# Front of a hybrid decoder layer: events and loads in another order, own gates in four column groups folded by one product, key bias through a diagonal, squares on two engines

**Profiler page.** The page is one execution under the profiler, slowest core; times in us unless marked ns, Lnnn a source line. Parts: engine busy times, 40 slices in busy tenths (PEclk is TensorE's granted clock), DMA queues, the critical chain, the costliest instruction groups (busy, mean ns, idle before and its releaser), DMA issues.

```text
span 438.1 us, 8023 instructions; the slowest of 8 cores (415.7 to 438.1 us)
## 1 busy us (share of the span) xinstructions
PE 420.1 (96%) x3054; PEld 386.9 (88%) x3054; DVE 202.8 (46%) x478; ACT 114.8 (26%) x268; POOL 35.8 (8%) x43
## 2 busy tenths in 40 slices
PE   5799998999999999999999999999999999999994
PEld 4577765999888888899999989998999999999993
DVE  0345514176268898856996312243361775000002
ACT  1234407763842222003010253411211110000001
POOL 0000000000000000003983000211000000000000
PEclk9899999898888888888888899999999999999999
DMA  6999999977226666567478977688999599999901
GB/s 142 323 297 334 314 339 327 328 261 222 84 97 197 206 239 224 191 236 259 157 243 269 316 253 250 233 300 148 277 338 318 206 286 341 340 343 335 325 2 50
DMA packets 18087, 109.02 MB, mean 249 GB/s; under 512 B 2160, under 2 KB 3200, under 8 KB 6528
## 3 DMA queue, kind: packets, MB, share of 16 engines
q1 hardware_dynamic: 17168, 105.96, 74.5%
q0 software_dynamic: 736, 2.13, 1.5%
q10 hardware_dynamic: 144, 0.40, 0.3%
HBM read 106.88 MB, written 1.61 MB: 248 GB/s over the span
## 4 chain that ended last, share of the span: by engine, by line
PE 90%; DMA 5%; DVE 2%; issue 1%; ACT 1%; DVEq 0%; SPq 0%; ACTq 0%
PE PS L871 56%; PE PS L748 4%; PE PS L640 3%; PE PS L712 3%; PE PS L713 3%; PE PS L714 3%; PE PS L646 3%; PE PS L643 3%; DMA XTR<-x_turned 3%; DMA RAW<-w_up 2%; PE PS L614 2%; PE PS L576 2%; PE PS L660 1%; PE PS L821 1%; DVE JUNK L1208 1%
## 5 line engine op out<-in xcount | busy, mean ns | idle before, releaser
L871 PEld LDWEIGHTS PS<-HF,RAW 128*128 128x128 f32 x1376 | 172.8, 205 | 2.4 <-issue 1.3
L871 PE MATMUL PS<-HF,RAW 128*128 128x132 f32 (+1 forms) x1376 | 174.4, 292 | 0.3 <-DMA RAW<-w_up 0.3
L1208 DVE SCALAR_TENSOR_TENSOR JUNK<-RAW,SILU 128x1024 f32<-128x1024 f32 x64 | 86.8, 1356 | 5.0 <-DVE JUNK L1208 0.5
L871 PE MATMUL PS<-U,RAW 128*128 128x132 f32 x512 | 57.8, 276 | 0.0
L871 PEld LDWEIGHTS PS<-U,RAW 128*128 128x128 f32 x512 | 57.7, 190 | 0.0
L1451 DVE SCALAR_TENSOR_TENSOR X<-PS,MOD,X 128x128 f32<-128x128 f32 (+1 forms) x32 | 7.0, 280 | 62.5 <-PE PS L871 62.5
L640 PE MATMUL PS<-WKH,XTH 128*128 128x512 f32 x56 | 23.8, 425 | 2.2 <-ACT WKH L905 2.2
L993 ACT ACTIVATE XPH<-XP,RSX 128x128 fp32r<-128x128 f32 x56 | 17.2, 389 | 32.6 <-PE PS L714 32.5
L712 PE MATMUL PS<-KHI,XPH 128*128 128x512 f32 x56 | 25.0, 446 | 0.0
L713 PE MATMUL PS<-KLO,XPH 128*128 128x512 f32 x56 | 24.3, 433 | 0.0
L714 PE MATMUL PS<-KHI,XPL 128*128 128x512 f32 x56 | 24.3, 433 | 0.0
(11 more groups left out here) (291 smaller groups left out, 437.7 us busy)
## 6 DMA issues: line engine op xcount, KB each, us to landing
RAW<-w_ada_rows SPq DMA_DIRECT2D x16, 1024.0 KB, 6.1
RAW<-w_up SPq DMA_DIRECT2D x16, 1024.0 KB, 8.6
RAW<-w_down SPq DMA_DIRECT2D x16, 1024.0 KB, 17.7
RAW<-w_ada SPq DMA_DIRECT2D x7, 1024.0 KB, 22.1
RAW<-w_xc SPq DMA_DIRECT2D x4, 1024.0 KB, 18.1
RAW<-w_cg SPq DMA_DIRECT2D x4, 1024.0 KB, 5.8
RAW<-w_bg SPq DMA_DIRECT2D x4, 1024.0 KB, 5.7
RAW<-w_v SPq DMA_DIRECT2D x4, 1024.0 KB, 6.1
```

Source lines behind the costliest of these rows:

```text
L871: ins = mm(out[:, t], weights(kind, i, t, k), x(k), start=first and k == 0, stop=last and k == KT - 1)
L1208: ins = stt(JUNK[:], raw_rows(slot)[:, t], 0.5, SILU[:, q], ALU.mult, ALU.mult, accum_out=MOD[:, m, q:q + 1])
```

**Old kernel.**

- median of 3 runs: 465.45 us (465.38 to 465.75)
- profiled execution: 439.73 us
- span of its slowest core: 438.1 us (415.7 to 438.1 over the cores)
- TensorE (PE) busy: 420.1 us, 96% of the span
- VectorE (DVE) busy: 202.8 us, 46%
- ScalarE (ACT) busy: 114.8 us, 26%
- transfers: 109.02 MB, 249 GB/s mean
- chain that ended last: PE 90%, DMA 5%, DVE 2%
- PE idle before the first L614 product, for RAW: 3.70 us
- PE idle before the first L640 product, for WKH: 2.24 us
- PE idle before the L660 products, for KP: 1.60 us

**Task.**

```python
def _layer(x, c, conv_prev, C0, n0, m0, w_ada, b_ada, g1n, g2n, w_in, ...):
    mod = (jax.nn.silu(c) @ w_ada + b_ada)[:, None, :]
    sh1, sc1, gt1, sh2, sc2, gt2 = jnp.split(mod, 6, axis=-1)
    h = _rmsnorm(x, g1n) * (1 + sc1) + sh1
    mix, ... = _mixer(h, conv_prev, C0, n0, m0, w_in, b_gate, ...)
    x = x + gt1 * mix
    h = _rmsnorm(x, g2n) * (1 + sc2) + sh2
    return x + gt2 * (jnp.square(jax.nn.relu(h @ w_up)) @ w_down), ...
...
def _mixer(h, ...):
    xc, bg, cg, q, k, v, o, ig, fg, ga, gb = _split_in(h @ w_in)
    # short gated convolution of cg * xc, gated by bg
    # chunkwise mLSTM over q, k (times DK ** -0.5), v with the gates
    i_pre = _softcap(ig + bgf[:N_HEADS])
    logf = jax.nn.log_sigmoid(_softcap(fg + bgf[N_HEADS:]))
    ...
    merged = jax.nn.sigmoid(ga) * y_a + jax.nn.sigmoid(gb) * y_b
    return merged @ w_out, ...
```

**Modification.**

- Events: `turned 0` comes before `xt 0`; some `ada` and `ownx` steps and the `dada` events behind the scores, V, O and the numerator stand elsewhere.
- Loads: the packed constants are split. Identity, parameters and the conditioning vectors come first; the rest, and the own inputs, behind the third weight pair. The conditioning vectors have no load of their own any more.
- Own gates: eight products with the 8 gate columns as the stationary side (padded to 32), in four column groups, over all 134 columns; VectorE copies the four partial results, and one product with a folding matrix adds them. The shift's part of the gates comes from a column of the same products.
- Key bias: VectorE multiplies the identity by the bias columns, and one product with ones spreads it; it stands before the decay sums.
- Squares of the prior rows: rows 0 to 3 on ScalarE, 4 to 6 on VectorE.

```diff
+DVE_ROWS = 4
...
-    ev = [("warm", 10), ("ada", 0), ("xt", 0), ("turned", 0), ("warm", 8), ("wk", 0), ...
+    ev = [("warm", 10), ("ada", 0), ("turned", 0), ("warm", 8), ("xt", 0), ("wk", 0), ...
...
-          ("kmm", 2, 0), ("ada", 2), ("kmm", 2, 1), ("turned", 2), ("wk", 4), ("xt", 4), ("kmm", 2, 2), ("ownx", 0), ...
+          ("kmm", 2, 0), ("kmm", 2, 1), ("ada", 2), ("kmm", 2, 2), ("turned", 2), ("wk", 4), ("xt", 4), ("ownx", 0), ...
...
-    ev += [("xsq", j) for j in range(2, NPRI)]
-    ev += [("xn", 0), ("lin", "K", 0), ("gown", 0), ("gates", 0), ("lin", "K", 1), ("decay", 0), ("decaymm", 0), ("keybias", 0), ("wl", 0), ("kbias", 0),
+    ev += [("xsq", j) for j in range(2, DVE_ROWS)]
+    ev += [("dsq", 0), ("lin", "K", 0), ("gpart", 0), ("xn", 0), ("gown", 0), ("gates", 0), ("lin", "K", 1), ("decay", 0), ("keybias", 0), ("decaymm", 0), ("wl", 0),
...
-    ev += [("scoremm", 0), ("lin", "BG", 2), ("scores", 0), ("lin", "BG", 3), ("conv", 0)] + some(1)
+    ev += [("scoremm", 0), ("lin", "BG", 2)] + some(1) + [("scores", 0), ("lin", "BG", 3), ("conv", 0)] + some(1)
     for h in range(H):
-        ev += [("lin", "V", h), ("C", h)] + some(2)
-    ev += [("lin", "O", 0), ("turn", 0)] + some(1) + [("lin", "O", 1), ("sturn", 0), ("lin", "O", 2), ("num", 0), ("lin", "O", 3), ("lin", "GA", 0),
+        ev += [("lin", "V", h), ("C", h)] + some((2, 1, 1, 0)[h])
+    ev += [("lin", "O", 0), ("turn", 0), ("lin", "O", 1), ("sturn", 0)] + some(2) + [("lin", "O", 2), ("num", 0)] + some(2) + [("lin", "O", 3), ("lin", "GA", 0),
...
-            sp.dma_start(CC[:], c_d).then_inc(S("c_in"), 16)
...
-                if n == 1:
+                if n == 2:
                     sp.dma_start(XO[:, :, 0:NH], x_own_d).then_inc(S("x_in"), 16)
+                    sp.dma_start(PACK[:, PACK1:PACKN], pack_d[:, PACK1:PACKN]).then_inc(S("pack2_in"), 16)
...
-            def gown(_):
-
-                pe.wait_ge(S("gt_done"), 1)
+            def gpart(_):
+
+                pe.wait_ge(S("consts_set"), 4)
                 pe.wait_ge(S("kout_act"), 3)
                 pe.wait_ge(S("kout_dve"), 4)
+                for k in range(KT):
+                    g = 32 * (k % 4)
+                    ins = mm(gate_part_ps[g:g + 32], WGP[:, k, :], HF[:, k, HALO:NB], start=k < 4, stop=k >= 4)
+                ins.then_inc(S("gate_own"), 1)
+                pe.wait_ge(S("gt_done"), 1)
                 for x in range(4):
...
                 ins.then_inc(S("gturn_mm"), 1)
-                pe.wait_ge(S("wgb_done"), 1)
-                for k in range(KT):
-                    mm(gate_own_ps, HF[:, k, HALO:HALO + L], WG[:, k, :], start=k == 0, stop=k == KT - 1)
-                mm(gate_bias_ps, ONES, WGB[:], start=True, stop=True)
+
+            def gown(_):
+
+                pe.wait_ge(S("gate_own"), 2)
+                mm(gate_own_ps, GO[:, 0:P], FOLD, start=True, stop=True)
+                mm(gate_bias_ps, col(GO[:, N:N + 1]), FOLD, start=True, stop=True)
                 for q in range(2):
-                    for k in range(KT):
-                        ins = mm(gate_s_ps[:, NS * q:NS * (q + 1)], WG[:, k, H * q:H * (q + 1)], HF[:, k, HALO + L:NH], start=k == 0, stop=k == KT - 1)
-                ins.then_inc(S("gown_mm"), 1)
+                    ins = mm(gate_s_ps[:, NS * q:NS * (q + 1)], FOLD[:, H * q:H * (q + 1)], GO[:, L:N], start=True, stop=True)
+                ins.then_inc(S("gate_own"), 1)
 
             def keybias(_):
 
-                pe.wait_ge(*evicted("K", 1))
-                for h in range(H):
-                    ins = mm(k_ps[:, h * P:(h + 1) * P], col(KF[:, h, N:N + 1]), IDENT, start=True, stop=True)
-                ins.then_inc(S("bk_mm"), 1)
+                pe.wait_ge(S("key_bias"), 1)
+                mm(k_ps, ONES, QF[:, :, 0:P], start=True, stop=True).then_inc(S("key_bias"), 1)
...
-            act.dma_start(PACK[:], pack_d).then_inc(S("pack_in"), 16)
-            act.wait_ge(S("c_in"), 16)
-            f(SIG[:], CC[:], ACT.Sigmoid).then_inc(S("sig_c"), 1)
+            act.dma_start(PACK[:, 0:PACK1], pack_d[:, 0:PACK1]).then_inc(S("pack_in"), 16)
+            act.wait_ge(S("consts_set"), 1)
+            f(JT[:], EPSC[:], ACT.Sigmoid)
+            act.wait_ge(S("pack_in"), 16)
+            f(SIG[:], CC, ACT.Sigmoid).then_inc(S("sig_c"), 1)
...
-                own.link(tt(WGT[:], WG, bc(MOD[:, SH1:SH1 + KT, 0], 2 * H), ALU.mult))
-                dve.tensor_reduce(WGB[:], WGT[:].rearrange("p k g -> p g k"), AX.X, ALU.add).then_inc(S("wgb_done"), 1)
+
+            def dsq(_):
+                for j in range(DVE_ROWS, NPRI):
+                    dve.wait_ge(xp_in[j], 16)
+                    ins = stt(SILU[:, j % 2], XP[:, j, :], 1.0, XP[:, j, :], ALU.mult, ALU.mult, accum_out=SSX[:, j:j + 1])
+                    if j < NPRI - 1:
+                        own.link(ins)
+                ins.then_inc(S("xrms"), 1)
+
+            def gpart(_):
+                dve.wait_ge(S("gate_own"), 1)
+                dve.tensor_copy(GO[:], gate_part_ps).then_inc(S("gate_own"), 1)
+
+            def diag(_):
+                dve.wait_ge(*evicted("K", 1))
+                for h in range(H):
+                    ins = ts(QF[:, h, 0:P], IDENT, KF[:, h, N:N + 1], None, ALU.mult)
+                ins.then_inc(S("key_bias"), 1)
```

More of the change, by code:

```diff
@@ L63 @@
 ADA_ORDER = [SC1, SH1, GT1, SC2, SH2, GT2]
+DVE_ROWS = 4
 def schedule():
-    ev = [("warm", 10), ("ada", 0), ("xt", 0), ("turned", 0), ("warm", 8), ("wk", 0), ("xt", 1), ("kmm", 0, 0), ("ada0b", 0), ("kmm", 0, 1),
+    ev = [("warm", 10), ("ada", 0), ("turned", 0), ("warm", 8), ("xt", 0), ("wk", 0), ("xt", 1), ("kmm", 0, 0), ("ada0b", 0), ("kmm", 0, 1),
           ("turned0b", 0), ("wk", 1), ("kmm", 0, 2), ("ada", 1), ("kmm", 1, 0), ("xt", 2), ("turned", 1), ("wk", 2), ("kmm", 1, 1), ("kmm", 1, 2),
           ("wk", 3), ("xt", 3),
-          ("kmm", 2, 0), ("ada", 2), ("kmm", 2, 1), ("turned", 2), ("wk", 4), ("xt", 4), ("kmm", 2, 2), ("ownx", 0), ("kmm", 3, 0), ("kmm", 3, 1),
+          ("kmm", 2, 0), ("kmm", 2, 1), ("ada", 2), ("kmm", 2, 2), ("turned", 2), ("wk", 4), ("xt", 4), ("ownx", 0), ("kmm", 3, 0), ("kmm", 3, 1),
           ("wk", 5), ("xt", 5), ("kmm", 3, 2),
@@ L76, in schedule @@
           ("h", 0), ("gout", 0)]
-    ev += [("xsq", j) for j in range(2, NPRI)]
-    ev += [("xn", 0), ("lin", "K", 0), ("gown", 0), ("gates", 0), ("lin", "K", 1), ("decay", 0), ("decaymm", 0), ("keybias", 0), ("wl", 0), ("kbias", 0),
-           ("kw", 0), ("kw", 1), ("lin", "Q", 0), ("kw", 2), ("kw", 3), ("kw", 4), ("lin", "Q", 1), ("kw", 5), ("kw", 6), ("xs", 0), ("lin", "XC", 0),
+    ev += [("xsq", j) for j in range(2, DVE_ROWS)]
+    ev += [("dsq", 0), ("lin", "K", 0), ("gpart", 0), ("xn", 0), ("gown", 0), ("gates", 0), ("lin", "K", 1), ("decay", 0), ("keybias", 0), ("decaymm", 0), ("wl", 0),
+           ("kbias", 0), ("kw", 0), ("kw", 1), ("lin", "Q", 0), ("kw", 2), ("kw", 3), ("kw", 4), ("lin", "Q", 1), ("kw", 5), ("kw", 6), ("xs", 0), ("lin", "XC", 0),
            ("lin", "XC", 1), ("nrow", 0)]
@@ L105 @@
 PACK_AT, PACKN = {}, 0
-for name, width_ in (("consts", 4 * P), ("params", 112), ("masks", 65), ("n0", H), ("w_gate", KT * 2 * H), ("conv0", 2 * KT), ("m0", 1),
-                     ("bg_rows", 2 * H), ("bg_cols", 2)):
+for name, width_ in (("ident", P), ("params", 112), ("c", 2 * KT), ("tris", 3 * P), ("masks", 65), ("n0", H), ("w_gate", KT * 2 * H), ("conv0", 2 * KT), ("m0", 1),
+                     ("bg_rows", 2 * H), ("bg_cols", 2), ("fold", 2 * H)):
     PACK_AT[name] = slice(PACKN, PACKN + width_)
     PACKN += width_
+PACK1 = PACK_AT["c"].stop
 EVENTS = schedule()
@@ L180, in build @@
     wk_d = din("w_k", [4, P, 2, H * DK])
-    c_d = din("c", [P, KT, 2])
     c_rows_d = din("c_rows", [P, 2, D])
@@ L204, in packed @@
         return PACK[:, PACK_AT[name]]
-    IDENT, TRI, STRI, NEG = (packed("consts")[:, i * P:(i + 1) * P] for i in range(4))
+    IDENT = packed("ident")
+    TRI, STRI, NEG = (packed("tris")[:, i * P:(i + 1) * P] for i in range(3))
     PAR, MASK = packed("params"), packed("masks")
@@ L215, in build @@
     BGR, BGC = packed("bg_rows"), packed("bg_cols")[0:H]
+    FOLD = packed("fold")
+    CC = packed("c").rearrange("p (k x) -> p k x", k=KT)
     ONESR = sb("ONESR", [P, P], F32R)
@@ L218, in build @@
     EPSC = sb("EPSC", [P, 1])
-    CC = sb("CC", [P, KT, 2])
     CP = sb("CP", [P, KT, 32])
@@ L225, in build @@
     WGA = sb("WGA", [P, KT, 32])
-    WGT = sb("WGT", [P, KT, 2 * H])
-    WGB = sb("WGB", [P, 2 * H])
+    WGP = sb("WGP", [P, KT, 32])
+    GO = sb("GO", [P, N + 2])
     PB = sb("PB", [P, 2 * H])
@@ L429, in build @@
     gate_ps, gate_t_ps = PS[:, 3, :], PS[:, 5, :].rearrange("p (c h q e) -> p h c e q", c=4, h=2, q=2)
+    gate_part_ps = PS[:, 4, P:P + N + 2]
     gate_own_ps, gate_bias_ps, gate_s_ps = PS[:, 4, 0:2 * H], PS[:, 4, 8:8 + 2 * H], PS[0:H, 4, 16:16 + 2 * NS]
@@ L485, in _ @@
             pool.memset(WGA[:], 0.0).then_inc(S("consts_set"), 1)
```

(37 more changed lines are left out.)

**Estimate beforehand.** TensorE, busy for 96% of the span, was taken to bound the kernel. The front's 2.4 us and the gate stage's net 0.3 us made 2.7 us less of 465.45: 462.7 us, between 459.8 and 465.6.

**Effect.** New time over old: 0.9477, so faster.

The changed kernel took 415.6 us (median of 6 runs, 414.98 to 416.92). The kernel before, run again beside it, took 438.13 to 440.14 us, against the 465.45 us that it had taken earlier. The ratio of the runs that are compared is 0.9477, with a 95% interval of 0.9447 to 0.9506. The forecast was 462.7 us out of 465.45, a ratio of 0.994. These numbers can't be understood without the granted clock: in the profiled execution of the kernel before, two cores ran TensorE at 0.81 for 160 us, and in the six runs of the changed kernel no core's mean clock is low enough for that (0.98 to 1.00).

The account below looks back on a forecast made before the run.

Parts of the forecast that it names:

- the base of the sum: Whole kernel: the earlier time of 465.45 us, from which the forecast took 2.7 us to reach 462.7 us.
- the late order of VectorE's row products: After V: row products move behind the sample turns and the numerator; TensorE has slack there, so nothing was counted.
- TensorE bounds the kernel: Whole span: TensorE is busy for 96%, so the change pays only where it idles or sheds work of its own.
- The modulation ahead of the XTL subtraction, and earlier transfers, bring 2.4 us at the front: Front: WKH starts 1.8 us sooner, first key block complete about 1.6 us sooner, first transfers about 0.5 us sooner; 2.4 us.
- a shorter pause behind the warm-up products would let the clock rise sooner: Front, behind the warm-up products: the clock may rise sooner; no size of its own within the front's 2.4 us.
- Own gates from 3.0 to 1.2 us: Own gates, 78.26 to 81.24 us: eight products in four column groups and three small folds save 1.8 us on TensorE.
- The bias ahead of the decay sums costs a wait of 1.5 us, so that the gate stage gains 0.3 us net: Gate stage: the bias waits for K's eviction, 0.40 us, and four VectorE operations, about 1.1 us; net 0.3 us less.
- The strongest way to the other side: Ahead of the numerator: late row products hold VectorE, stalling TensorE by 4 us; with the bias's wait 467 us; slower 0.16.
- The sharing of the squares: Squares of the prior rows: sharing them shortens a side chain that doesn't hold TensorE; no saving counted.

Follow-up runs that it names:

- the first four experiments: Changed kernel with late order, gates or front put back, or key bias later: 442.12, 439.35, 443.87, 436.71 us, against 443.08 of the kernel before.

**Why the prediction was wrong.**

The forecast was faster by 2.7 us, 462.7 us with a range of 459.8 to 465.6; measured were 415.6 us, in a comparison of ratio 0.9477 (0.9447 to 0.9506). The direction was right, the size wrong by far, for two separate reasons.

**The step that failed first is the base of the sum.** It starts at 465.45 us and takes each saving off it, as if both kernels ran at the same clock: a change of the clock was put at nothing, without a reason, although the spans of the kernel before went from 415.7 to 438.1 us in one execution of 439.73 us. The runs showed that the base itself moves with the clock, 439.2 us beside the changed kernel, and that the clock makes about 17 us of the gain measured there.

**The second is the late order of VectorE's row products,** counted at nothing because "TensorE has slack there". Alone it was worth 4.1 us, more than the whole forecast.

**The main cause of the measured outcome is the granted clock.** On the kernel before, pairs of cores fell to a granted clock of 0.81 for 160 us; in the profile it was cores 2 and 3, from 94 to 253 us, where core 3 did 944 matmul instructions in 159 us and core 4, at full clock, 1096. The time is that of the slowest core, so one such pair sets it. Later the same kernel before took 422.1 us in the runs in which no pair fell, mostly 438 us with one such stretch on its slowest pair (446 and 448 us in two runs), and 460 to 466 us with two. The changed kernel has the same steps lower down: 415.6 us without such a fall of the clock, 434 to 436 us with one. The 465.45 us measured first fit the step of two falls, and the 438.1 to 440.1 us measured beside the changed kernel the step of one, though the clock of those six runs wasn't seen. So, as an estimate from these medians, of the 23.6 us between 439.2 us (the middle one of the runs beside it) and 415.6 us, about 17 are a fall that one side had and the other did not (439.2 less 422.1), and about 6.5 are the change (422.1 less 415.6; the 422.1 is from another chip). On cores without a fall, on one chip, the change is worth 7.3 us, 418.5 against 411.2.

**Whether the change makes falls rarer stays open,** and with it whether the code has a share in those 17 us. Each run is counted as 8 chances: four pairs of cores, two falls at most on each. For it: the changed kernel had none in 48 chances in the runs of the result and 4 in 40 beside the kernel before's 19 in 56. Against it: with its gates, its front or the place of its bias put back, on another chip, the falls were 10 in 56, 8 in 64 and 10 in 48, beside 17 in 88 of the kernel before, and the late order alone had 6 in 32. The rate differs between chips with the same code (19 in 56, 17 in 88), and the whole change was not run on that last one. What is shown is that the changed kernel can fall, that it then loses its 20 us too, and that at equal clock the change is worth 1.7% and not 5.2%.

Point by point, at equal clock:

- *TensorE bounds the kernel.* Right in the main: it is busy for 95% of the span after as well, though the chain that ended last is TensorE's for 75% of the span, after 90%, and VectorE's for 12%.
- *The modulation ahead of the XTL subtraction, and earlier transfers, bring 2.4 us at the front.* Right in size and in its main mechanism. With the old front alone put back the median core took 413.8 us against 411.2 to 412.3, and the slowest 417.1 against 415.6: 1.5 to 2.6 us. In the traces of one chip the first gate product stands at 68.5 us in the mean with the old front and at 66.2 with the new one (old gates) or 66.3 (bias later), 2.2 to 2.3 us. The first modulation product starts at 9.4 us instead of 9.9, near the 0.5 us foreseen for the transfers: it now waits for the conditioning vectors, which come with the packed constants, where it had waited for its weights. That a shorter pause behind the warm-up products would let the clock rise sooner did not come: in the first 40 us the cores of the changed kernel were at half clock for 5.1 us on average, those of the kernel before that showed no 0.81 for 4.0.
- *Own gates from 3.0 to 1.2 us.* Nearly right: 0.67 us for the group products, and 0.72 us from the first fold to the second key product. From the first of the own keys' products to the second block of them it is 5.84 us on every core instead of 7.37, so 1.5 us less and not 1.8.
- *The bias ahead of the decay sums costs a wait of 1.5 us, so that the gate stage gains 0.3 us net.* The wait was right, 1.62 us; its price was mis-sized. With only the bias moved behind the decay sums the slowest core took 411.1 us instead of 415.6. The pause comes just ahead of the bias product and then products of 4 to 32 columns, and after it the granted clock drops to half (1.2 of 2.4 GHz) for 6.8 us on core 7, which does the last decay sums and part of the query product at half speed. Between 70 and 93 us the eight cores of the changed kernel were at half clock for 5.1 us on average, those with the bias later for 0.9 us: 4.2 us at half speed lose 2.1 us, and with the wait that makes 3.7 us. The drop does not come on every core that makes the pause. From the second block of the own keys' products to the first product of `G` the changed kernel takes 26.71 us on core 2, which waits 1.6 us like the others and stays at full clock, and 30.0 us on the five cores with 6.8 us at half clock; with the bias later it is 24.85 us on the cores at full clock. So the place of the bias costs 1.9 us, and the half clock another 3.3 us where it comes. The stage as a whole costs about 1 us more than the old one (411.2 to 412.3 against 410.5 us) instead of 0.3 less.
- *The row products moved behind the sample turns and the numerator: TensorE has slack there, nothing counted.* This failed. The row products are VectorE's, over rows of the weights, for the modulation of later stages. Put alone into the kernel before, this order took 4.1 us off the cores without a fall (418.5 to 414.4). The prediction had read the waits of the slowest core, which was at 0.81 in that stretch, so that TensorE was the later engine and waited for nothing. On a core at full clock TensorE waited 3.2 us for the weighted own keys (KWO), which VectorE made only behind three row products, and on three of six cores a stretch of half clock followed (3.4, 3.4 and 6.8 us). The wait and half of those stretches, averaged over the six cores, make 3.2 and 1.1 us, an estimate near the 4.1 measured.
- *The strongest way to the other side: VectorE, held by late row products, stalls the numerator by 4 us.* It did not come: on core 4 of the changed kernel TensorE starts the numerator at 227.29 us without a wait, while VectorE is in a row product.
- *The sharing of the squares doesn't hold TensorE.* It was not run by itself.

The wait that set this term, core 4 of the kernel before, and the same place in the changed kernel:

```profile
223.53 1.23 DVE L1208 SCALAR_TENSOR_TENSOR JUNK<-RAW,SILU 128x1024 f32<-128x1024 f32 x1
...
224.94 0.69 DVE L1374 TENSOR_TENSOR KWO<-PS,WW 128x512 f32<-128x512 f32 x1 [0.17 <-DVE JUNK L1208]
...
225.89 0.60 PE L576 MATMUL PS<-PACK,KF 128*4 128x128 f32 x4 [3.15 <-DVE KWO L1374]
```

```profile
218.17 0.69 DVE L1405 TENSOR_TENSOR KWO<-PS,WW 128x512 f32<-128x512 f32 x1 [8.06 <-PE PS L583]
...
222.37 0.60 PE L583 MATMUL PS<-PACK,KF 128*4 128x128 f32 x4
```

Before, VectorE goes from row product to KWO with 0.17 us between, so it is late and TensorE stands for 3.15 us. After, VectorE itself has waited 8.06 us for the turned keys, and TensorE has no wait.

The half clock behind the bias, windows from 80 to 92 us of core 7 and of core 2 of the changed kernel, then of core 0 with the bias later:

```profile
80.00:92.00 12.00, 10.41 (x57) 9.97 (x58) 6.49 (x18) 3.86 (x13) 0.00 (x0) 0.72 0.90 305
```

```profile
80.00:92.00 12.00, 10.38 (x87) 9.73 (x87) 6.58 (x18) 5.11 (x18) 0.00 (x0) 1.00 0.99 339
```

```profile
80.00:92.00 12.00, 12.00 (x103) 11.52 (x103) 9.65 (x30) 8.07 (x29) 0.00 (x0) 1.00 1.01 337
```

57 instructions in 12 us at half clock for 6.8 of them, 87 at full clock with the same pause, 103 at full clock without it. Not each core with the bias later stays at full clock: cores 2 and 4 of that run show 0.86 in this window, and half clock for 3.4 us.

The terms, from the traces of the two kernels, as means over the cores that showed no 0.81 (six before, eight after), in us:

| from, to | before | after | difference |
|---|---|---|---|
| start, first gate product of the prior rows | 68.8 | 66.6 | -2.2 |
| first, second block of the own keys' products, with the own gates between | 7.4 | 5.8 | -1.5 |
| there, first product of `G` | 27.1 | 29.2 | +2.1 |
| there, end | 312.1 | 307.0 | -5.2 |

They add up to the 6.8 us by which the mean spans differ (418.9 and 412.1); the 3.6 us between the first two rows are the same in both. In the kernel with the late order alone the last row is 307.7 us, so that order brings 4.4 of the 5.2 us; the rest of that row was not told apart. Row by row the forecast had 2.4 less, 1.8 less, 1.5 more and nothing.

**What to carry to other kernels.**

Look at the granted clock of every core before pricing anything, and read waits from a core at full clock: a core that is held back can lack a wait for the engine beside it (here 3.2 us), so moves that would help at full clock look worthless there. Before a large gain is credited to a change, run old and new in turns and compare cores of equal clock; here that turns 5.2% into less than 2%. And look twice at a new dependency between a dense product and thin ones: here a pause of 1.6 us cost another 2.1 us on average, 3.3 us on five cores of eight, through the clock behind it.

**What the runs showed of the hardware.**

- The granted clock of 0.81 comes to two neighbouring cores within 0.2 us of each other (93.9 and 94.1 us on cores 3 and 2), while no other core of that run shows it. Where it did not come to all cores, it lasted about 160 us, however the work went on (159.6 and 159.8 us in the profiles of two kernels, from 81 to 240 us in that of a third), and began at 94 us, at 92 and 272 us, and at 81 us in these three. On the chip of the first four experiments it came on every core in every run, on one die in pieces of 15.2 us. The Trainium skill (TensorE: Matmul & The Clock Gate, Part 1) tells of a peak-current limit that takes a die to 13/16 of the clock and holds it while the load lasts. The level agrees, 0.81; the traces differ on the rest, since two cores of a die fell while its other two did not, and on that last chip it ended and came again within the same kind of work.
- The clock at half speed can cost more than the pause that comes before it: in the changed kernel, all of whose cores make a pause of 1.6 us ahead of the bias product, the work from the second block of the own keys' products to `G` took 26.7 us on the core that stayed at full clock and 30.0 us on the five that were at half clock for 6.8 us.
